# Mixture of experts from HBM: expert weights asked for as gate, up, down of one expert, then of the next

**Profiler page.** How to read it: one execution, slowest core, us unless ns; L and a number is a source line. 1 busy time by engine, 2 the same in 40 slices (tenths; PEclk the granted TensorE clock), 3 DMA queues, 4 the chain that set the end, 5 groups by cost and what they waited for, 6 DMA issues and landing times.

```text
span 1240.0 us, 13802 instructions
## 1 busy us (share of the span) xinstructions
PE 1044.9 (84%) x4580; PEld 487.1 (39%) x4581; DVE 425.7 (34%) x959; ACT 183.9 (15%) x374; POOL 147.1 (12%) x254
## 2 busy tenths in 40 slices
PE   5999879459998989389999999988991899889890
PEld 4644544423332333154554546433451333333220
DVE  1998644621111111442525324341136111111116
ACT  1014340111111111101211111110010111111110
POOL 1021100120110010101302122110002101101000
PEclk9999879569998999779999999998985899989895
DMA  9713372928999999863827648269035589999933
GB/s 338 277 52 108 103 281 103 380 86 324 423 419 421 422 422 386 291 242 123 311 97 271 221 151 273 77 228 365 1 147 205 227 323 422 421 423 422 423 143 131
DMA packets 81936, 325.04 MB, mean 262 GB/s; under 512 B 8679, under 2 KB 17575, under 8 KB 73557
## 3 DMA queue, kind: packets, MB, share of 16 engines
q1 hardware_dynamic: 59469, 259.69, 53.2%
q0 software_dynamic: 16800, 47.96, 11.1%
q10 hardware_dynamic: 5616, 16.71, 3.9%
HBM read 301.04 MB, written 35.23 MB: 271 GB/s over the span
## 4 chain that ended last, share of the span: by engine, by line
PE 61%; DMA 22%; DVE 9%; issue 3%; SPq 2%; ACT 2%; POOL 1%; ACTq 0%; POOLq 0%; DVEq 0%
PE ps L1727 14%; PE ps L1812 13%; DMA scratch<-in_w_e_up_dram 9%; PE ps L1751 6%; DMA ring<-in_w_e_down_dram 6%; PE ps L2167 5%; PE ps L1858 4%; PE ps L2067 3%; PE ps L2021 2%; PE ps L1850 2%; DMA scratch<-in_state_ret_dram 2%; DMA ring<-in_w_in_a_dram 2%; SPq L548 2%; PE ps L2089 1%; PE ps L2078 1%
## 5 line engine op out<-in xcount | busy, mean ns | idle before, releaser
L1727 PE MATMUL ps<-ring,scratch 128*64 128x512 f32 x768 | 181.0, 626 | 18.7 <-DMA ring<-in_w_e_up_dram 12.6
L1812 PE MATMUL ps<-xT,ring 128*128 128x320 f32 x640 | 179.4, 439 | 1.0 <-ACT xT L852 0.8
L1812 PEld LDWEIGHTS ps<-xT,ring 128*128 128x128 f32 x640 | 121.9, 192 | 59.1 <-issue 11.4
L1335 DVE SCALAR_TENSOR_TENSOR scratch<-scratch,ps 64x512 f32<-64x512 f32 x38 | 28.4, 747 | 327.8 <-ACT scratch L878 327.8
L1727 PE MATMUL ps<-scratch 128*64 128x512 f32 x448 | 103.7, 617 | 11.0 <-DMA scratch<-in_w_e_up_dram 9.8
L1727 PEld LDWEIGHTS ps<-ring,scratch 128*64 128x64 f32 x768 | 56.1, 144 | 125.4 <-issue 111.5
L1751 PE MATMUL ps<-ring,scratch 128*64 128x512 f32 x384 | 87.1, 595 | 5.1 <-DMA ring<-in_w_e_down_dram 3.2
L1430 DVE SCALAR_TENSOR_TENSOR scratch<-scratch 128x256 f32<-128x256 f32 x240 | 74.8, 388 | 0.4 <-DVE scratch L1411 0.2
L1615 DVE SCALAR_TENSOR_TENSOR scratch<-scratch,ps 128x512 f32<-128x512 f32 x64 | 44.0, 687 | 73.9 <-PE ps L2089 66.8
L878 ACT ACTIVATE scratch<-ps 64x512 f32<-64x512 f32 x38 | 22.5, 592 | 288.7 <-PE ps L1727 288.7
L1727 PEld LDWEIGHTS ps<-scratch 128*64 128x64 f32 x448 | 32.5, 142 | 71.4 <-issue 60.7
(11 more groups left out here) (337 smaller groups left out, 1028.3 us busy)
## 6 DMA issues: line engine op xcount, KB each, us to landing
ring<-in_w_e_gate_dram SPq DMA_DIRECT2D x22, 2048.0 KB, 19.8
ring<-in_w_e_up_dram SPq DMA_DIRECT2D x22, 2048.0 KB, 25.0
ring<-in_w_e_down_dram SPq DMA_DIRECT2D x22, 2048.0 KB, 29.6
scratch<-in_w_e_gate_dram SPq DMA_DIRECT2D x10, 2048.0 KB, 23.3
scratch<-in_w_e_up_dram SPq DMA_DIRECT2D x10, 2048.0 KB, 28.0
scratch<-in_w_e_down_dram SPq DMA_DIRECT2D x10, 2048.0 KB, 34.3
ring<-in_w_in_c_dram SPq DMA_DIRECT2D x8, 2048.0 KB, 15.9
scratch<-in_state_ret_dram POOLq DMA_DIRECT2D x32, 512.0 KB, 6.9
```

Of the source, the lines that this page charges most:

```text
L1335: dve.scalar_tensor_tensor(hid[HALF[hf], :], sg[HALF[hf], :], tabf[HALF[hf], bass.ds(i, 1), 2], ps[HALF[hf], B_GU + hf, :], ALU.mult, ALU. ...
L1727: ins = pe.matmul(ps[HALF[hf if j else 1 - hf], B_GU + hf, :], xgT[:, k, HALF[hf]], e_slot(3 * n + j)[:, k * D_FF:(k + 1) * D_FF], start=k ...
L1812: ins = pe.matmul(bank(j)[:, 0:TOK], w[:, k, k0:k0 + P], xT[:, k, :], start=k == 0, stop=k == KD - 1)
```

**Timings so far.**

| what | value |
|---|---|
| median of 3 executions | 1240.86 us (1239.53 to 1243.15) |
| the profiled execution's own time | 1241.83 us |
| its span | 1240.0 us |
| PE busy | 1044.9 us (84%) |
| mean rate of DMA over the span | 262 GB/s |
| gate-up products, line 1727, weights of sets 0 and 1 | 768 matmuls, 181.0 us |
| the same, set 2 | 448 matmuls, 103.7 us |
| down products, line 1751, both groups | 608 matmuls, 137.8 us |
| share of DMA in the chain that ended last | 22% |
| of it the up blocks into `scratch`, the down blocks into `ring` | 9%, 6% |
| ask to landing, median: gate, up, down blocks into `ring` | 19.8, 25.0, 29.6 us |

**Computes.**

```python
def _moe(x, w_router, b_router, wg, wu, wd):        # D_MODEL 1024, D_FF 512, 16 experts
    ...
    _, local = lax.top_k(in_group, TOP_K)           # two experts of one group for each token
    ...
    for e in range(N_EXPERTS):
        hid = jax.nn.silu(xt @ wg[e]) * (xt @ wu[e])
        y = y + gates[:, e:e + 1] * (hid @ wd[e])
```

**Patch.** In the loop of a layer, one turn asks for three experts. Before, the gate and up blocks of expert e+1 stood ahead of the down block of expert e; now an expert's three blocks stand together. The first and the last ask outside the loop are moved to match. Waits, places and products are the same.

```diff
 def experts(l):
     first_experts(l)
     sp.wait_ge(S["plan_ready"], l + 1)
-    gate_up_loads(l, 0, SETS, 1)
     with sp.Fori(1, N_EXP // SETS) as i:
         for r in range(SETS):
-            gate_up_loads(l, (r + 1) % SETS, i * SETS + (r + 1), i + (r + 1) // SETS)
+            gate_up_loads(l, r, i * SETS + r, i)
             down_load(l, r, i * SETS + r, i)
+    gate_up_loads(l, 0, N_EXP - 1, N_EXP // SETS)
     down_load(l, 0, N_EXP - 1, N_EXP // SETS)
```

**Effect.** Slower: a run takes 0.6% more time than it did.

The changed kernel took 1248.98 us (median of 7, 1248.22 to 1253.26) beside 1243.15 us (median of 7, 1239.53 to 1244.41) for the kernel before. The ratio over all executions is 1.006, 95% interval 1.0044 to 1.0075, so slower by a little over half a percent. By that ratio it is 7.5 us; the two medians differ by 5.8 us, and the profiled spans, 1246.9 against 1240.0 us, by 6.9 us.

A forecast was written before the change was run, and what follows sets the result against it. The weight stream was taken to bound the kernel from the middle of each expert stage. A loss of 5 to 6 us per layer, 11 in all, plus a little for TensorE's clock, gave 1252 us, range 1244 to 1259.

The forecast's parts named there:

- the weight stream bounds both expert stages from their middle on: From each expert stage's middle, weights run at 420 GB/s with the queue never empty; a 2.097 MB block costs 5.0 us.
- a layer's end hangs on expert 14's up block: TensorE's last wait for weights is for this block, landing at 464 and 1165 us; only products follow it.
- TensorE wants expert 14's gate and up before expert 13's down: Expert 13's down block now stands ahead of expert 14's up block, one block too early: 5.0 us later in each layer.
- the stream dry early in a stage: Early in the stage, one hole is filled and others open: about 7 us dry before, 8 after, nothing gained.
- The strongest way to the other side: Filled early hole outweighs both new ones, hidden by slower transfers; stream ahead by over one block: 1235 us; faster 0.09.
- the sum, 11 us for both layers: Later block and early holes together: 5 to 6 us in each layer, 11 in all, with a little for TensorE's clock.
- a lower clock after longer waits: TensorE's clock is lower after longer waits, adding a little to the 11 us; no separate size given.

**Why the prediction came out right, and what was too large in it.**

The main cause: in the changed kernel one more down block, expert 13's, stands ahead of the last gate and up blocks that TensorE waits for, those of expert 14, in a stream that has no more holes by then (400 GB/s and more in every slice from 1028 to 1187 us). Put ahead of them alone, in the order of before, that block cost 5.5 and 5.8 us in the two layers and took the kernel to 1.0096 of its time; with the order of before restored from expert 13's gate on, and all else as changed, the kernel was back at 0.9997.

- The prediction said that the weight stream bounds both expert stages from their middle on and that a layer's end hangs on expert 14's up block. This held. Its products started 196.4 and 196.3 us after a layer's first ask, against 192.0 and 191.4 us: 4.4 and 5.0 us later, where one block at 420 GB/s takes 5.0 us.
- It said that TensorE wants expert 14's gate and up before expert 13's down, since the down product of a chunk is issued behind the gate-up of the next. This held. TensorE's waits for down blocks fell from 3.2 us to none, and those for up blocks rose from 22.4 to 31.6 us.
- It is the place in the stream that counts and not the time of the ask. With the old order restored at the end, expert 14's up block was asked for 3.9 us later than before in the second layer, counted from the first ask, and its products, released by that block in both, started at the same time, 191.5 against 191.4 us. The Trainium skill, "DMA: Bandwidth & Descriptors", section "Queues, rings and completion order", says that a queue's descriptors are consumed in ring order on each DMA engine; the trace agrees with that, by those two pairs of numbers.
- The prediction had the stream dry early in a stage for about 7 us before and 8 after, so nothing gained. This held almost exactly: in the first 54 us after the first ask the stream moved 353 and 351 GB/s before and 354 and 351 GB/s after. Expert 4's down block did go into the hole that expert 2's second chunk makes, and expert 3's and expert 5's, which hold back gates whose places are free, made two others. Why the change brings nothing there is thus shown: that hole filled alone, with no others opened, took the kernel to 0.9916.
- The strongest way to the other side, a stream so slow that it hides the new holes and lies ahead by more than one block (1235 us), did not come: the rate is 400 GB/s and more on both sides of the new holes, and both show in it, as slices of 266 and 178 GB/s.
- What was too large is the sum, 11 us for both layers. The profile has 6.9 us: 0.65 us ahead of the first ask, 4.4 and 5.0 us in the two stretches up to expert 14's products, and 3.0 us given back in between, from expert 14 of the first layer to the first ask of the second (506.9 against 510.0 us). The sum put 5 to 6 us in each stage, with a part for holes that turned out even. The one block alone, in the order of before, cost 5.5 and 5.8 us in the stretches, so the rest of the new order gave about 1 us back in each; with the end restored the stretches differ from before by −0.7 and +0.1 us, so it is not shown what gave it back.
- The other part of it, a lower clock after longer waits, added nothing at expert 14. TensorE's wait ahead of expert 14's products was shorter in the changed kernel (3.00 and 2.98 us, 4.45 and 4.28 before), as part of the delay is taken by a wait ahead of expert 13's. Nor do the products grow with the wait: expert 14's took 8.41 and 10.04 us behind waits of 3.0 us, 8.78 and 9.90 us behind 4.45 and 4.28 us before, and 9.88 and 8.69 us behind 10.1 us where expert 13's down block alone was put ahead; the 32 products of a chunk that waited for nothing took 7.09 us. (The granted clock was 0.50, which is 1.2 GHz, in 1165.62 to 1170.00 us before and in 1172.59 to 1176.00 us after, right behind these waits, and 1.00, 2.4 GHz, from 1150.40 to 1157.50 us before, behind no wait.) Expert 13's took 8.78 us in the changed kernel and 7.09 before, but ahead of a wait that the stream ends, so that did not move the end.
- Of the 3.0 us given back, 1.6 lie in the second layer's first chunk, from the start of its gate-up products to the first ask (10.3 us before, 8.7 after). In both, TensorE had been idle for 20 us, done 8 short matmuls (1.94 us) and been idle for another 1.5 us ahead of them; its granted clock stood at 0.50, which is 1.2 GHz, until about 969.9 us, 6 us into the chunk, before, and until about 970.4 us, 3 us into it, after. Three further kernels with other orders of the same asks have 10.05 to 10.08 us for these products, like the kernel before (10.05), so the 8.48 us of the changed kernel is no part of the change that these runs show. Whether it recurs was not tried. Of the rest, 0.4 lie in expert 14's own products of the first layer and 1.1 between the two stages, where the cause stays open. The timed runs, whose ratio says 7.5 us, lie between the profile and the sum.

**What to carry to other kernels.**

When a stream of transfers is never dry, order it by when the consumer wants the blocks, not by when their places fall free: in this kernel a block sooner than wanted pushed the blocks behind it by about its own length, and the last wait for weights decided when a layer ended. Where the stream does run dry, look for one ask that waits behind another whose place is not free yet, and move that one alone: here that took 7.4 us off the profiled span, while the uniform reordering filled the same hole and opened two others.

**What the runs showed of the hardware that was not expected.**

SyncE's asks themselves can take long. Most records of an ask are 0.33 to 0.38 us, but in the kernel before, whose down blocks land 29.6 us (median, into `ring`) after their ask, some are far longer. From the timeline of SyncE's queue, before:

```profile
1077.69 7.56 SPq L548 DMA_DIRECT2D scratch<-in_w_e_gate_dram  x1
1085.35 1.80 SPq L548 DMA_DIRECT2D scratch<-in_w_e_up_dram  x1
1088.50 0.38 SPq L551 DMA_DIRECT2D ring<-in_w_e_down_dram  x1
```

In the changed kernel, whose down blocks land 20.0 us after their ask, the longest ask of the second layer's stage took 1.95 us and of the first's 2.30 us. The chain of waits before counts 2% of the span to SyncE's line 548, which invites one to speed up the asks. The runs speak against it: with the new order and the end of the old, expert 14's up block was asked for 3.9 us later than before, counted from the second layer's first ask, and was used at the same time. That a long ask comes from a well filled queue fits these numbers, but was not tried by itself.
